# Feeding the MLP's second weight matrix straight from float32 instead of from bfloat16 copies

## The chip, the cores and the metric

One Trainium2 chip, all 8 of its cores; each core works on one of the 8 batch elements and the cores exchange nothing. The metric is the time of one execution on the device in microseconds (us), taken from the slowest core.

A core has five queues of instructions that run beside each other. TensorE (PE) multiplies matrices, VectorE (DVE) and ScalarE (ACT) work elementwise, GpSimd (POOL) does some elementwise work, and SyncE (SP) only starts transfers. Transfers (DMA) are carried out by 16 DMA engines that all queues of the core share. A transfer that changes the number type on its way, here from float32 to bfloat16, is started from POOL in this kernel and goes through its software queue (q0 in the profile); SP and ACT start plain transfers through hardware queues (q1, q10).

## The reference, cut to what matters

Two layers of a token mixer over 2048 latent tokens and 256 context tokens, 1024 features wide. Each layer has this form:

```python
h = modulate(rmsnorm(x, norm1_g[l]), sh1, sc1)        # shifts and scales from silu(c) @ ada_w[l] + ada_b[l]
y, _ = token_mixers(h @ w_in[l], ...)                 # RG-LRU, gated linear attention, mLSTM heads
x = x + g1 * (y @ w_out[l])
x = x + g2 * sq_relu_mlp(modulate(rmsnorm(x, norm2_g[l]), sh2, sc2), mlp_w1[l], mlp_w2[l])

def sq_relu_mlp(h, w1, w2):                           # w1: 1024 x 4096, w2: 4096 x 1024, all float32
    return jnp.square(jax.nn.relu(h @ w1)) @ w2
```

The context stream goes through the same weights in the first layer. At the end the latent tokens are normalised once more and written out.

## The kernel before, in words

Everything that is multiplied is bfloat16, the weights lie in device memory as float32. Per layer there is a **mixing stage** and an **MLP stage**.

The mixing stage (some 545 us of layer 0) runs 30 pieces of work, 6 groups of heads by 5 chunks of tokens, through a software pipeline of 38 steps: `for n in range(NF + LAG + 1)` in each engine's program, NF = 30 and LAG = 7. One step spans several pieces at different depths. On POOL a step issues transfers and does some elementwise products. In layer 0 the steps also work off the rest of the modulation weights `ada_w`, in 40 halves of 256 columns: two halves a step in steps 1 to 14 and one a step in steps 15 to 26. POOL issues a half one step ahead into one of four buffers `AH` (`ada_half`, L1978 to L1982), once PE has finished the half that held the buffer; PE multiplies it at the end of its step (L870). POOL also loads each group's projection weights (`group_weights`, WB0q to WB1g), the gate weights GW of the recurrent heads at step 15, and, one every other step, converts the MLP weights: `mlp_weights` (L1952) reads 2 MB of float32 and writes a bfloat16 copy of 1 MB to device memory, units 0 to 7 (first products, tensor `w1s`) and then units 8 to 15 (second products, tensor `w2s`). In layer 0 these are steps 4 to 34, in layer 1 steps 2 to 32. All of POOL's transfers go through the one software queue in the order of issue.

The MLP stage runs three passes over the tokens: 768 tokens in each, except the last pass of layer 1, which has 512. A pass multiplies units 0 to 7 (`h @ w1`) and then units 8 to 15 (the second products, in four quarters of two units). The units come through a ring of three buffers RING, 1 MB each: unit number i of the whole run goes to buffer i mod 3. SP issues all 96 loads in order (L535 to L550), each after PE has finished the unit that held the buffer (`free`), so PE works on one unit while up to two are loaded or loading. Before the first load of a layer SP waits for all 16 copies (L536). PE waits for the load of each unit at L968 and L982. Between the quarters of a pass PE does the output projection of the next pass's tokens. POOL has no elementwise work in the MLP stage; in the last layer it issues the 16 transfers of finished tokens (L2111). At the start of layer 1 its program waits for the end of layer 0's mixing (`ended`), loads `small`, waits for the last unit of the first products of pass 2 and loads the weights of the recurrent heads (`lru`, five transfers).

Of the kernel before, what the change touches and what calls it, by code (L numbers as in the profile page):

```python
# [14 lines left out]
TC = 256  # L15
# [107 lines left out]
def free(e, old):  # L123
    if old is not None:
        e.wait_ge(*old[0].at(*old[1]))
# [80 lines left out]
def program(counts, strict):  # L206
# [9 lines left out]
    prm_d = din('prm', [DEPTH, 128, NPRM]); fg_d = din('fg', [128, D]); cst_d = din('cst', [128, NCST])  # L216
    out_d = nc.dram_tensor('out', [TL, D], F32, kind='ExternalOutput').ap()
    w1s_d = nc.dram_tensor('w1s', [DEPTH, 8, 128, 8, 512], BF16, kind='Internal').ap()
    w2s_d = nc.dram_tensor('w2s', [DEPTH, 4, 128, 32, 256], BF16, kind='Internal').ap()
    xs_d = nc.dram_tensor('xs', [128, 8, T], F32, kind='Internal').ap()  # L220
    xc_d = nc.dram_tensor('xc', [2, 128, T], F32, kind='Internal').ap()
    xb_d = nc.dram_tensor('xb', [2, 128, T], BF16, kind='Internal').ap()
# [14 lines left out]
    def v3(ap, b):  # L237
        return ap.rearrange('p (a b) -> p a b', b=b)

    def sig(name):  # L240
        return Sig(nc, name, counts, strict)
# [177 lines left out]
    d_w2g = sig('d_w2g'); d_wl = sig('d_wl'); d_w24 = sig('d_w24'); d_gw = [sig('d_gw%d' % i) for i in range(3)]  # L419
    d_wx = [sig('d_wx%d' % i) for i in range(2)]; d_wga = [sig('d_wga%d' % i) for i in range(2)]  # L420
    d_wb = {(i, n): sig('d_wb%d%s' % (i, n)) for i in range(2) for n in 'qkvg'}
    d_wo = sig('d_wo'); d_bg = [sig('d_bg%d' % i) for i in range(DEPTH)]; d_ring = [sig('d_ring%d' % i) for i in range(NR)]
    d_out = [sig('d_out%d' % i) for i in range(2)]
    pe_x = sig('pe_x'); pe_ada = sig('pe_ada'); pe_norm = sig('pe_norm'); pe_lr = sig('pe_lr')
    pe_ga = sig('pe_ga'); pe_mlp = sig('pe_mlp'); pe_fin = sig('pe_fin')
# [8 lines left out]
    def ended(e, l):  # L434

        e.wait_ge(*g_at.at('y', l, NF - 1))
        e.wait_ge(*v_lu.at('y', l, NK - 1))
# [6 lines left out]
    def early(e, l):  # L444

        e.wait_ge(*out_done(l, NF - 6))
        e.wait_ge(*v_at.at('s', l, NG - 1, 1))
# [5 lines left out]
    def h_ready(l, c):  # L453
# [3 lines left out]
        p = [0, 0, 1, 2, 2][c]  # L457
        return a_mlp.at('h1', l - 1, p, 1, 7)

    def last_n(l, p):  # L460
        return len(PASSES[l][p][2]) - 1


    def sync_program(e):
        e.dma_start(out=CST, in_=cst_d).then_inc(*d_cst.landed())
        for l in range(DEPTH):
            e.dma_start(out=PRM[:, l, :], in_=prm_d[l]).then_inc(*d_prm.landed(l))
        e.dma_start(out=CCT, in_=cc_d).then_inc(*d_cc.landed())
        for it in range(NCH):
            if it >= 3:  # L470
                e.wait_ge(*pe_x.at(it - 3, 1))
            src = ctx_d[it * 128:(it + 1) * 128, :] if it < 2 else x_d[(it - 2) * 128:(it - 1) * 128, :]
            e.dma_start(out=ST[it % 3], in_=src).then_inc(*d_st[it % 3].landed(it))
        e.wait_ge(*v_load.at('x', NCH - 1, 1))
        for k in KORDER:
            e.dma_start(out=xs_d[:, k, :], in_=XL[:, k, :]).then_inc(*(d_xk if k > 4 else d_xs if k > 0 else d_x0).landed(k))
        ring = Slots()
        unit = 0
        for l in range(DEPTH):
            for a in range(2):  # L480
                for c, (t0, n, _) in enumerate(CHUNKS):
                    e.wait_ge(*v_ga.at('cv', l, a, c, 3))
                    e.dma_start(out=xc_d[a, :, t0:t0 + n], in_=XC[a][:, t0:t0 + n]).then_inc(*d_xc.landed(l, a, c))

            def inputs(k):
                a, d, u, c, i = unit_of(k)
                t0, n, _ = CHUNKS[c]
                if k >= 2:
                    e.wait_ge(*g_lu.at('b', l, k - 2))
                e.dma_start(out=LXS[k % 2][:, 0:n], in_=xc_d[a, :, t0:t0 + n]).then_inc(*d_lx[k % 2].landed(l, k))  # L490

            def gate_inputs(k):
                a, d, u, c, i = unit_of(k)
                t0, n, _ = CHUNKS[c]
                if k >= 1:
                    e.wait_ge(*pe_lu.at('i', l, k - 1))
                e.dma_start(out=LXB[:, 0:n], in_=xb_d[a, :, t0:t0 + n]).then_inc(*d_lb.landed(l, k))

            def forward_out(k):
                a, d, u, c, i = unit_of(k)  # L500
                t0, n, _ = CHUNKS[c]
                e.wait_ge(*v_lu.at('h', l, k))
                e.dma_start(out=hf_d[a, :, t0:t0 + n], in_=LE[k % 2][:, 0:n]).then_inc(*d_hs[k % 2].landed(l, k))

            def forward_in(k):
                a, d, u, c, i = unit_of(k)
                t0, n, _ = CHUNKS[c]
                f = same_chunk(k)
                e.wait_ge(*d_hs[f % 2].at(l, f))
                if k == 5:  # L510
                    e.wait_ge(*out_done(l, 14))
                elif k == 15:
                    e.wait_ge(*pe_at.at('g', l, NF - 1))
                if before_in_slot(k) is not None:
                    e.wait_ge(*g_lu.at('n', l, before_in_slot(k)))
                e.dma_start(out=held(l, k), in_=hf_d[a, :, t0:t0 + n]).then_inc(*d_hl[k % 2].landed(l, k))

            e.wait_ge(*d_xc.at(l, 1, 4))
            e.wait_ge(*d_xb.at(l, 1, 4))
            lru_room(e, l)  # L520
            e.wait_ge(*pe_at.at('mb', l))
            gate_inputs(0)
            inputs(0)
            inputs(1)
            gate_inputs(1)
            for k in range(NK + 1):
                if 0 <= k - 1 and unit_of(k - 1)[1] == 0:
                    forward_out(k - 1)
                if k < NK and unit_of(k)[1] == 1:
                    forward_in(k)  # L530
                if k + 2 < NK:
                    gate_inputs(k + 2)
                    inputs(k + 2)

            early(e, l)  # L535
            e.wait_ge(*d_bg[l].at(NU - 1))  # L536
            for p in range(len(PASSES[l])):
                ns = len(PASSES[l][p][2])
                for u in range(NU):
                    i = unit % NR  # L540
                    if p == 0 and u == NR - 1:
                        e.wait_ge(*v_lu.at('y', l, NK - 1))
                    if u < 8:
                        free(e, ring.swap(i, pe_mlp, 'w1', l, p, 4 * u + 3, ns - 1))
                        e.dma_start(out=v3(RING[i], 512), in_=w1s_d[l, u]).then_inc(*d_ring[i].landed(l, p, u))
                    else:
                        q, h = (u - 8) // 2, (u - 8) % 2
                        free(e, ring.swap(i, pe_mlp, *(('w2', l, p, q) if h == 0 else ('o', l, p, 2 * q + 1, ns - 1))))
                        e.dma_start(out=v3(RING[i], 256), in_=w2s_d[l, q, :, h * 16:(h + 1) * 16, :]).then_inc(*d_ring[i].landed(l, p, u))
                    unit += 1  # L550
        e.wait_ge(*d_out[0].at(2, 2))
        e.wait_ge(*d_out[1].at(2, 3))


    def tensor_program(e):
# [48 lines left out]
        for l in range(DEPTH):  # L604
# [357 lines left out]
            for p, (p0, pn, subs) in enumerate(passes):  # L962
# [14 lines left out]
                for q in range(4):  # L977
                    for f in range(32):
                        u = 8 + 2 * q + f // 16
                        i = (sum(len(PASSES[m]) for m in range(l)) + p) * NU + u  # L980
                        if f % 16 == 0:
                            e.wait_ge(*d_ring[i % NR].at(l, p, u))  # L982
                        for kt in range(2):
                            for s, (t0, n, _) in enumerate(subs):
                                b = 4 + kt * 2 + s
# [947 lines left out]
    def gpsimd_program(e):  # L1933
        def cols(w, c0, n=128):
            return w[:, c0:c0 + n].rearrange('(k p) f -> p k f', p=128)
# [13 lines left out]
            for i, n in enumerate('qkvg'):  # L1949
                e.dma_start(out=WB[g % 2][n], in_=cols(win_d[l], c0 + 384 * i)).then_inc(*d_wb[g % 2, n].landed(l, g))  # L1950

        def mlp_weights(l, us):  # L1952
            for u in us:
                if u < 8:
                    e.dma_start(out=w1s_d[l, u], in_=cols(w1_d[l], u * 512, 512)).then_inc(*d_bg[l].landed(u))
                else:
                    q, h = (u - 8) // 2, (u - 8) % 2
                    e.dma_start(out=w2s_d[l, q, :, h * 16:(h + 1) * 16, :],
                                in_=wm2_d[l][h * 2048:(h + 1) * 2048, q * 256:(q + 1) * 256].rearrange('(f p) c -> p f c', p=128)).then_inc(*d_bg[l].landed(u))

        def ada(js):
            for j in js:
# [20 lines left out]

        for l in range(DEPTH):
            if l > 0:
                ended(e, l - 1)
                small(l)
                e.wait_ge(*pe_mlp.at('w1', l - 1, 2, 31, 1))
                lru(l)
                e.wait_ge(*pe_mlp.at('o', l - 1, 2, 7, 1))  # L1990
                group_weights(l, 2)
                group_weights(l, 3)
# [65 lines left out]
            for n in range(NF + LAG + 1):  # L2058
# [9 lines left out]
                if l == 0:  # L2068
                    for j in range(len(HALVES)):
                        if half_step(j) - 1 == n:  # L2070
                            ada_half(j)
                n0 = 4 if l == 0 else 2
                if n % 2 == 0 and n0 <= n <= n0 + 2 * NU - 2:
                    mlp_weights(l, [(n - n0) // 2])
                if 0 <= n - 2 < NF and not is_gla(n - 2):
                    weight_columns(n - 2)
                if 0 <= on - 1 < NF and is_gla(on - 1) and n < K0:
# [26 lines left out]
            if l == DEPTH - 1:  # L2104
                e.wait_ge(*v_mlp.at('xo', l, 0, 7, last_n(l, 0)))
                e.dma_start(out=FG, in_=v3(fg_d, 128)).then_inc(*d_fg.landed())
                for p, (p0, pn, _) in enumerate(PASSES[l]):
                    for j in range(pn // 128):
                        r0 = p0 - TC + j * 128
                        e.wait_ge(*v_fin.at('y', p, j))  # L2110
                        e.dma_start(out=v3(out_d[r0:r0 + 128, :], 128), in_=OT[j % 2]).then_inc(*d_out[j % 2].landed(p, j))  # L2111

    with nc.Block() as block:
        block.tensor(tensor_program)
# [44 lines left out]
```

## Time and profile before

| | |
|---|---|
| median of 3 runs | 2318.57 us (2318.07 to 2324.84) |
| the profiled execution's own time | 2324.07 us |
| its span, slowest core (core 5) | 2322.5 us |
| spans of cores 0 to 7 | 2314.6, 2305.2, 2306.6, 2320.0, 2297.5, 2322.5, 2297.3, 2309.1 us |
| busy on core 5: PE, DVE, ACT, POOL | 86%, 48%, 48%, 19% |
| share of 16 DMA engines: q0 (from POOL), q1 (from SP), q10 (from ACT) | 30.8%, 19.5%, 3.1% |

The span runs from the first to the last instruction of one core; the 1.6 us between span and time lie around it. The page cuts the span into 40 slices of 58 us. Slices 3 to 11 hold the mixing stage of layer 0, 12 to 21 its MLP stage, then the same of layer 1 from slice 22 and 30 on. A wait is put down to what came last; "issue" is time for which the profile shows no reason. PEclk is the clock that TensorE was granted, as a share of 2.4 GHz.

### The profile page before, as it was taken

The page shows a single profiled execution, that of the slowest core. Times are in us where ns is not written, and L with a number is a line of the kernel's source. Part 1 is how long each engine was busy: PE and PEld are TensorE (multiplying, and loading weights), DVE is VectorE, ACT ScalarE, POOL GpSimd, SP SyncE. Part 2 cuts the span into 40 slices and gives each one's busy share as a digit, 9 for nine tenths or more (in the row PEclk, how much of TensorE's full clock was granted, in tenths as well). Part 3 has the DMA queues.
Part 4 walks back from the last instruction along what each step waited for, and adds up shares of the span by engine and source line. Part 5 has one row for each costly group of instructions (what it writes and reads, how often), then busy time and mean ns, then how long its engine had stood idle before and what let it go on. Part 6 is the DMA issues. An engine that isn't in the chain of part 4 may idle for free.

```text
span 2322.5 us, 44521 instructions; the slowest of 8 cores (2297.3 to 2322.5 us)
## 1 busy us (share of the span) xinstructions
PE 2001.0 (86%) x15198; PEld 1176.4 (51%) x15198; DVE 1125.3 (48%) x1904; ACT 1108.4 (48%) x2168; POOL 446.0 (19%) x489
## 2 busy tenths in 40 slices
PE   4688788888469999999996989998855999999995
PEld 3345445545236566666653445655523566665542
DVE  5655554677644224424502556668764432541432
ACT  3747557867533124314503478887763321430321
POOL 1113223565510000000001112347451000000000
PEclk9789889989579999999998899999857999999998
DMA  8999999974722224424255444675452222352352
GB/s 194 250 138 125 131 117 122 145 111 84 181 74 91 91 73 154 155 73 145 91 128 91 98 55 55 92 118 100 83 155 95 91 92 73 109 168 87 127 182 73
DMA packets 214393, 268.23 MB, mean 115 GB/s; under 512 B 69216, under 2 KB 174752, under 8 KB 200864
## 3 DMA queue, kind: packets, MB, share of 16 engines
q0 software_dynamic: 166512, 89.62, 30.8%
q1 hardware_dynamic: 38304, 148.51, 19.5%
q10 hardware_dynamic: 9360, 27.26, 3.1%
q8 instruction: 130, 2.13, 0.4%
q14 instruction: 87, 0.71, 0.1%
HBM read 304.63 MB, written 72.61 MB: 162 GB/s over the span
## 4 chain that ended last, share of the span: by engine, by line
PE 70%; ACT 7%; DVE 7%; issue 6%; DMA 6%; POOL 3%; DVEq 0%; ACTq 0%; POOLq 0%; SPq 0%
PE psum L563 44%; PE psum L990 20%; DMA AH<-ada_w 3%; ACT BUF L1479 1%; DMA ST<-x 1%; PE psum L777 1%; DVE GSC L1015 1%; DVE LE L1026 1%; DMA GW<-gatew 1%; ACT LR L1479 1%; ACT H L1479 1%; ACT LE L1479 1%; PE psum L805 1%; DVE GPL L1026 1%; POOL LRS L2056 1%
## 5 line engine op out<-in xcount | busy, mean ns | idle before, releaser
L563 PE MATMUL psum<-H,RING 128*128 128x384 bf16 (+2 forms) x2816 | 481.2, 334 | 21.8 <-ACT H L1479 21.8
L563 PEld LDWEIGHTS psum<-H,RING 128*128 128x128 bf16 x2816 | 277.1, 98 | 221.0 <-issue 29.6
L990 PE MATMUL psum<-A1Y,RING 128*128 128x384 bf16 (+2 forms) x2112 | 359.3, 331 | 6.2 <-DVE XT L1023 6.2
L1023 DVE SCALAR_TENSOR_TENSOR XT<-psum,MOD,XT 128x384 f32<-128x384 f32 (+2 forms) x176 | 104.3, 625 | 466.2 <-PE psum L990 403.4
L1479 ACT ACTIVATE TM<-psum 128x384 f32<-128x384 f32 (+2 forms) x352 | 175.9, 500 | 299.8 <-PE psum L563 154.3
L990 PEld LDWEIGHTS psum<-A1Y,RING 128*128 128x128 bf16 x2112 | 206.2, 98 | 156.8 <-issue 11.5
L1015 DVE TENSOR_TENSOR A1Y<-TM 128x384 bf16<-128x384 f32 (+2 forms) x264 | 149.5, 570 | 191.5 <-ACT TM L1479 191.1
L1015 DVE TENSOR_TENSOR GSC<-psum,CB 128x1024 bf16<-128x1024 f32 x108 | 131.6, 1218 | 88.6 <-PE psum L757 67.6
L1479 ACT ACTIVATE H<-XT 128x384 bf16<-128x384 f32 (+2 forms) x88 | 42.5, 525 | 268.1 <-DVE XT L1023 268.1
L563 PE MATMUL psum<-BUF,WO 128*128 128x384 bf16 (+2 forms) x704 | 125.2, 341 | 8.2 <-DVE BUF L1023 8.2
L990 PE MATMUL psum<-A1X,RING 128*128 128x384 bf16 (+2 forms) x704 | 121.7, 331 | 0.0
L2111 POOL DMA_DIRECT2D out<-LASTB x16 | 13.5, 847 | 523.1 <-DVE LASTB L1023 453.5
L2034 POOL TENSOR_TENSOR BUF<-GZ,GRS 128x512 bf16<-128x512 f32 (+1 forms) x60 | 78.6, 1310 | 181.4 <-ACT GRS L1479 158.9
L1023 DVE SCALAR_TENSOR_TENSOR TN<-XT,A,RS 128x384 f32<-128x384 f32 (+2 forms) x136 | 80.3, 622 | 44.2 <-ACT RS L1479 22.5
L563 PEld LDWEIGHTS psum<-BUF,WO 128*128 128x128 bf16 x704 | 70.6, 101 | 61.4 <-issue 14.5
L1942 POOL DMA_DIRECT2D W<-w_in x2 | 1.8, 887 | 511.1 <-PE psum L563 511.1
L990 PEld LDWEIGHTS psum<-A1X,RING 128*128 128x128 bf16 x704 | 68.9, 98 | 48.9
L1026 DVE TENSOR_TENSOR_SCAN GPL<-RST,GPL 128x512 f32<-128x512 bf16 (+1 forms) x60 | 66.0, 1141 | 46.5 <-ACT GPL L1479 46.5
L1015 DVE TENSOR_TENSOR A1X<-TM 128x384 bf16<-128x384 f32 (+2 forms) x88 | 49.8, 570 | 57.1 <-ACT TM L1479 56.8
L1479 ACT ACTIVATE BUF<-psum 128x512 bf16<-128x512 f32 (+1 forms) x80 | 43.1, 554 | 60.3 <-PE psum L563 59.8
L1226 DVE TENSOR_TENSOR_SCAN GS<-GU,GDF 128x1152 bf16<-128x1152 f32 (+1 forms) x24 | 63.8, 2698 | 12.2 <-ACT GU L1479 12.2
L2027 POOL TENSOR_TENSOR MH<-MT 128x256 f32<-128x256 f32 x54 | 49.6, 919 | 92.3 <-DVE MT L1015 90.0
(227 smaller groups left out, 3325.4 us busy)
## 6 DMA issues: line engine op xcount, KB each, us to landing
RING<-w1s SPq DMA_DIRECT2D x48, 1024.0 KB, 5.9
RING<-w2s SPq DMA_DIRECT2D x48, 1024.0 KB, 5.1
AH<-ada_w POOLq DMA_DIRECT2D x40, 512.0 KB, 16.5
w1s<-mlp_w POOLq DMA_DIRECT2D x16, 1024.0 KB, 14.9
w2s<-mlp_w POOLq DMA_DIRECT2D x16, 1024.0 KB, 13.4
XT<-xs ACTq DMA_DIRECT2D x5, 3072.0 KB, 14.4
xs<-XL SPq DMA_DIRECT2D x8, 1152.0 KB, 20.7
xs<-XT ACTq DMA_DIRECT2D x3, 3072.0 KB, 13.5
```

The source lines that it names most:

```text
L563: inst = e.matmul(out, lhsT=lhsT, rhs=rhs, start=(i == 0), stop=(i == len(pairs) - 1))
L777: e.matmul(psum[hs, b * 512 + j * 128:b * 512 + (j + 1) * 128], lhsT=v3(GS[gi % 2][d][:, 0:64 * NCH], NCH)[hs, :, sl - 1], rhs=GQD[gi % 2] ...
L805: e.matmul(ps((5 + h) * 512 + (j * 2 + d) * 65, 65), lhsT=QC[gi % 2][hs, tok], rhs=v3(GS[gi % 2][d], NCH)[hs, :, sl - 1], start=False, sto ...
L990: inst = e.matmul(ps(b * 512, n), lhsT=v3(RING[i % NR], 256)[:, f % 16, kt * 128:(kt + 1) * 128], rhs=a1t(l, f, t0 - p0, n), start=(f == 0 ...
L1015: return e.tensor_tensor(out=out, in0=in0, in1=in1, op=op)
L1023: return e.scalar_tensor_tensor(out=out, in0=in0, scalar=sc, in1=in1, op0=op0, op1=op1)
L1026: return e.tensor_tensor_scan(out=out, data0=d0, data1=d1, initial=init, op0=ALU.mult, op1=ALU.add)
L1226: e.tensor_tensor_scan(out=GS[gi % 2][d][:, 0:m * NCH], data0=GU[d][:, 0:m * NCH], data1=GDF[d][:, 0:m * NCH], initial=0.0, op0=ALU.add, o ...
L1479: return e.activation(out=out, in_=in_, func=func, **kw)
L2027: e.tensor_tensor(out=MH[n % 2][:, 2 * p:2 * p + 2].rearrange('p t h f -> p h t f'), in0=t[:, :, :, 0, :], in1=t[:, :, :, 1, :], op=ALU.ad ...
L2034: e.tensor_tensor(out=Y[:, gi + 2, t0:t0 + w], in0=GZ[n % 2][:, 0:w], in1=GRS[:, 0:w], op=ALU.mult).then_inc(*g_at.up('y', l, n))
L2056: e.tensor_tensor(out=LRS[:, 0:w], in0=LRS[:, 0:w], in1=held(l, k), op=ALU.mult).then_inc(*g_lu.up('n', l, k))
```

## The change

The copy `w2s` is gone. POOL now loads units 8 to 15 itself, from the float32 weights straight into the ring with conversion on the way, in every pass: 48 loads through the software queue in place of 16 conversions through it and 48 loads from SP. They have semaphores of their own (`d_rw`). The order of the ring and what each load waits for stay; the list is made once by `ring_order` and each of the two queues picks its own units from it. SP keeps units 0 to 7 and waits only for the 8 copies of `w1s`. These are made in steps 18 to 32 in both layers. POOL's loads for layer 1 (`small`, `lru`) move in among its ring loads, and in the last layer the finished tokens are sent from SP, between its ring loads.

```diff
+    def ring_order():
...
+        for l in range(DEPTH):
+            for p in range(len(PASSES[l])):
+                ns = len(PASSES[l][p][2])
+                for u in range(NU):
+                    if u < 8:
+                        old = ring.swap(unit % NR, pe_mlp, 'w1', l, p, 4 * u + 3, ns - 1)
+                    else:
+                        q, h = (u - 8) // 2, (u - 8) % 2
+                        old = ring.swap(unit % NR, pe_mlp, *(('w2', l, p, q) if h == 0 else ('o', l, p, 2 * q + 1, ns - 1)))
+                    out.append((l, p, u, unit % NR, old))
...
             early(e, l)
-            e.wait_ge(*d_bg[l].at(NU - 1))
...
-                    else:
-                        q, h = (u - 8) // 2, (u - 8) % 2
-                        free(e, ring.swap(i, pe_mlp, *(('w2', l, p, q) if h == 0 else ('o', l, p, 2 * q + 1, ns - 1))))
-                        e.dma_start(out=v3(RING[i], 256), in_=w2s_d[l, q, :, h * 16:(h + 1) * 16, :]).then_inc(*d_ring[i].landed(l, p, u))
-                    unit += 1
+            e.wait_ge(*d_bg[l].at(7))
+            for m, p, u, i, old in ring_order():
+                if m != l or u > 7:
+                    continue
+                if p == 0 and u == NR - 1:
+                    e.wait_ge(*v_lu.at('y', l, NK - 1))
+                free(e, old)
+                e.dma_start(out=v3(RING[i], 512), in_=w1s_d[l, u]).then_inc(*d_ring[i].landed(l, p, u))
+                if l == DEPTH - 1 and p > 0 and u > 2:
+                    finished_tokens(p - 1, u - 3)
+                    if u == 7:
+                        finished_tokens(p - 1, 5)
...
-                            e.wait_ge(*d_ring[i % NR].at(l, p, u))
+                            e.wait_ge(*d_rw[i % NR].at(l, p, u))
...
+        def weights_in(l, p, u, i, old):
+            if u < 8:
+                return
+            free(e, old)
+            q, h = (u - 8) // 2, (u - 8) % 2
+            e.dma_start(out=v3(RING[i], 256),
+                        in_=wm2_d[l][h * 2048:(h + 1) * 2048, q * 256:(q + 1) * 256].rearrange('(f p) c -> p f c', p=128)).then_inc(*d_rw[i].landed(l, p, u))
+
+        def mlp_weights(l, u):
+            e.dma_start(out=w1s_d[l, u], in_=cols(w1_d[l], u * 512, 512)).then_inc(*d_bg[l].landed(u))
...
-                n0 = 4 if l == 0 else 2
-                if n % 2 == 0 and n0 <= n <= n0 + 2 * NU - 2:
-                    mlp_weights(l, [(n - n0) // 2])
+                if n % 2 == 0 and 18 <= n <= 32:
+                    mlp_weights(l, (n - 18) // 2)
...
+            else:
+                ended(e, l)
+                small(l + 1)
+            for m, p, u, i, old in ring_order():
+                if m == l and (p, u) not in ((0, 0), (0, 1)):
+                    weights_in(m, p, u, i, old)
+                    if l < DEPTH - 1 and (p, u) == (2, 10):
+                        e.wait_ge(*pe_mlp.at('w1', l, 2, 31, 1))
+                        lru(l + 1)
```

## Rows read from the trace of the kernel before

**Rows 1.** Page part 2: busy share of the 16 DMA engines, 40 slices.

```profile
DMA  8999999974722224424255444675452222352352
```

**Rows 2.** Chain of waits, core 5: start us, length us, what.

```profile
301.16 18.48 DMA AH<-ada_w
774.44 20.80 PE psum L990 x128
2252.29 13.56 PE psum L990 x62
2267.49 13.56 PE psum L990 x62
```

**Rows 3.** Windows, core 5: busy PE PEld DVE ACT POOL, clock, DMA, GB/s.

```profile
193.00:272.00 79.00, 62.11 (x740) 38.32 (x737) 45.52 (x70) 47.01 (x95) 21.21 (x23) 0.89 1.16 127
272.00:350.00 78.00, 62.77 (x759) 38.99 (x756) 40.81 (x56) 44.67 (x87) 22.61 (x25) 0.87 1.02 123
1352.00:1419.00 67.00, 58.40 (x610) 34.95 (x606) 42.09 (x60) 48.80 (x100) 11.36 (x12) 0.95 0.47 64
1419.00:1475.00 56.00, 53.01 (x613) 33.18 (x605) 38.97 (x45) 44.27 (x87) 15.21 (x18) 1.00 0.53 70
```

**Rows 4.** Waits of PE, core 5, 145:193, 193:272, 272:350, 350:410: us, times, longest.

```profile
PE psum L563 <- DMA AH<-ada_w: 5.5, 2, 3.4
...
PE psum L563 <- DMA AH<-ada_w: 7.0, 2, 4.1
...
PE psum L563 <- DMA AH<-ada_w: 8.7, 3, 3.9
...
PE psum L563 <- DMA GW<-gatew: 1.9, 1, 1.9
```

**Rows 5.** Timeline of POOL, core 5: start us, us, instruction.

```profile
183.58 0.89 POOL L1955 DMA_DIRECT2D w1s<-mlp_w  x1
...
408.01 1.15 POOL L1958 DMA_DIRECT2D w2s<-mlp_w  x1
...
601.46 1.18 POOL L1958 DMA_DIRECT2D w2s<-mlp_w  x1
```

**Rows 6.** DMA of core 5: queue and issues, 200:300, then 549:570.

```profile
q0 software_dynamic: 22052, 11.72, 104.3%
AH<-ada_w POOLq DMA_DIRECT2D x12, 512.0 KB, 18.9
...
w2s<-mlp_w POOLq DMA_DIRECT2D x1, 1024.0 KB, 8.9
```

**Rows 7.** Waits of PE on core 4, 145:350.

```profile
PE psum L563 <- DMA AH<-ada_w: 2.3, 2, 2.1
```

**Rows 8.** Timeline of SP, core 4, then core 5: ring loads.

```profile
605.29 116.72 SPq L545 DMA_DIRECT2D RING<-w1s  x8
...
625.98 117.65 SPq L545 DMA_DIRECT2D RING<-w1s  x8
```

**Rows 9.** Spans and granted clocks of the cores.

```profile
core 4: 2297.5 us, clock 0.926
core 5: 2322.5 us, clock 0.919
```

**Rows 10.** w2s copies, all; the one at 579.5; two AH at 173.0.

```profile
L1958 POOL DMA_DIRECT2D w2s<-mlp_w x16: 1143/1192/1208, 408.0 to 1688.5; - x16
...
DMA to landing us min/median/max: 29.5/29.5/29.5
...
DMA to landing us min/median/max: 5.8/6.7/7.6
```

**Rows 11.** Timeline at the end, core 5; then one DMA group.

```profile
2318.38 0.84 POOL L2111 DMA_DIRECT2D out<-LASTB  x1 [4.08 <-DVE LASTB L1023]
...
xc<-XC SPq DMA_DIRECT2D x16, 256.0 KB, 2.2
```

**Rows 12.** Landing of Wga, core 5, 1130:1175.

```profile
DMA to landing us min/median/max: 7.1/7.6/8.2
```

More of the change, by code:

```diff
@@ L218, in program @@
     w1s_d = nc.dram_tensor('w1s', [DEPTH, 8, 128, 8, 512], BF16, kind='Internal').ap()
-    w2s_d = nc.dram_tensor('w2s', [DEPTH, 4, 128, 32, 256], BF16, kind='Internal').ap()
     xs_d = nc.dram_tensor('xs', [128, 8, T], F32, kind='Internal').ap()
@@ L421, in program @@
     d_wb = {(i, n): sig('d_wb%d%s' % (i, n)) for i in range(2) for n in 'qkvg'}
-    d_wo = sig('d_wo'); d_bg = [sig('d_bg%d' % i) for i in range(DEPTH)]; d_ring = [sig('d_ring%d' % i) for i in range(NR)]
+    d_wo = sig('d_wo'); d_bg = [sig('d_bg%d' % i) for i in range(DEPTH)]; d_ring = [sig('d_ring%d' % i) for i in range(NR)]; d_rw = [sig('d_rw%d' % i) for i in range(NR)]
     d_out = [sig('d_out%d' % i) for i in range(2)]
@@ L458, in h_ready @@
         return a_mlp.at('h1', l - 1, p, 1, 7)
+    def ring_order():
+        ring = Slots()
+        out, unit = [], 0
+        for l in range(DEPTH):
[8 more added lines that the diff above has]
+                    out.append((l, p, u, unit % NR, old))
+                    unit += 1
+        return out
     def last_n(l, p):
@@ L476, in sync_program @@
             e.dma_start(out=xs_d[:, k, :], in_=XL[:, k, :]).then_inc(*(d_xk if k > 4 else d_xs if k > 0 else d_x0).landed(k))
-        ring = Slots()
-        unit = 0
         for l in range(DEPTH):
@@ L533, in sync_program, with finished_tokens @@
                     inputs(k + 2)
+            def finished_tokens(p, j):
+                r0 = PASSES[l][p][0] - TC + j * 128
+                e.wait_ge(*v_fin.at('y', p, j))
+                e.dma_start(out=v3(out_d[r0:r0 + 128, :], 128), in_=OT[j % 2]).then_inc(*d_out[j % 2].landed(p, j))
             early(e, l)
-            e.wait_ge(*d_bg[l].at(NU - 1))
[L537 to L545, printed above, removed]
-                    else:
-                        q, h = (u - 8) // 2, (u - 8) % 2
-                        free(e, ring.swap(i, pe_mlp, *(('w2', l, p, q) if h == 0 else ('o', l, p, 2 * q + 1, ns - 1))))
-                        e.dma_start(out=v3(RING[i], 256), in_=w2s_d[l, q, :, h * 16:(h + 1) * 16, :]).then_inc(*d_ring[i].landed(l, p, u))
-                    unit += 1
+            e.wait_ge(*d_bg[l].at(7))
[10 more added lines that the diff above has]
+                        finished_tokens(p - 1, 5)
+            if l == DEPTH - 1:
+                for j in range(PASSES[l][2][1] // 128):
+                    finished_tokens(2, j)
         e.wait_ge(*d_out[0].at(2, 2))
@@ L1950, in group_weights @@
                 e.dma_start(out=WB[g % 2][n], in_=cols(win_d[l], c0 + 384 * i)).then_inc(*d_wb[g % 2, n].landed(l, g))
[L1952 to L1959, printed above, removed]
+        def weights_in(l, p, u, i, old):
[7 more added lines that the diff above has]
+            e.dma_start(out=w1s_d[l, u], in_=cols(w1_d[l], u * 512, 512)).then_inc(*d_bg[l].landed(u))
         def ada(js):
@@ L1985, in gpsimd_program @@
             if l > 0:
[L1986 to L1989, printed above, removed]
                 e.wait_ge(*pe_mlp.at('o', l - 1, 2, 7, 1))
@@ L2106, in gpsimd_program @@
                 e.dma_start(out=FG, in_=v3(fg_d, 128)).then_inc(*d_fg.landed())
[L2107 to L2111, printed above, removed]
+            else:
[7 more added lines that the diff above has]
+                        lru(l + 1)
     with nc.Block() as block:
```

## The prediction, made before the changed kernel was run

> **What bounds the kernel now.** I read the page's slices first. The 16 DMA engines stand at 8 and 9 tenths in the first nine slices and at 2 to 5 in nearly all the others [rows 1]: only the mixing stage of layer 0, where the halves of ada_w and the conversions share POOL's software queue, is short of transfers. The chain of waits agrees. In that stretch it runs through loads of AH, one of them 18.48 us long, while in the MLP stage it is plain PE work: 20.80 us for 128 matmuls, so 10.4 us for a unit of 64. In the last pass a quarter of two units starts every 2267.49 - 2252.29 = 15.2 us, so 7.6 us a unit [rows 2].
>
> Then the windows, five steps of the pipeline in each. Steps 5 to 9 and 10 to 14 of layer 0 take 79 and 78 us, with a DMA share over 1 and a granted clock of 0.89 and 0.87. The same steps of layer 1, which have the conversions but no ada_w, take 67 and 56 us with a share of 0.47 and 0.53 and a clock of 0.95 and 1.00 [rows 3]. Some of the difference is PE's own work on ada_w. What is lost to late loads, the waits of PE tell: 5.5 us for AH in steps 0 to 4, 7.0 in steps 5 to 9, 8.7 in steps 10 to 14, and 1.9 for GW right after [rows 4]. The first conversion is issued at 183.58, the last of w1s before the first of w2s at 408.01 [rows 5]. Both waits in steps 0 to 4 are for loads issued before 183.58, so no conversion is to blame for them.
>
> Core against core gives a second measure. On core 4 the same waits from 145 to 350 sum to 2.3 us in place of 21.2 [rows 7, 4], its ring starts at 605.29 and not at 625.98 [rows 8], and its span is 2297.5 against 2322.5 [rows 9]. So 20.7 of the 25.0 us between these cores are there when the MLP stage of layer 0 begins. The slowest core sets the time, and it is slow because of the stretch in which the change takes transfers away.
>
> **The change part by part.** My sum is made on core 5, whose execution took 2324.07 us.
>
> *Steps 4 to 16 of layer 0 lose their conversions.* From 200 to 300 us the software queue wrote 11.72 MB in 22052 packets [rows 6]. In 100 us, six steps, there are three conversions, 3.15 MB, so some 8.5 MB of it stay, which at the same rate are 73 us of traffic in 100: the queue falls idle between bursts, and AH no longer lands behind a conversion. I count the waits for AH in steps 5 to 14 and the one for GW as gone: 7.0 + 8.7 + 1.9 = 17.6 us. Shorter stalls should also lift the clock, since the two stretches with the longest of them are granted 0.89 and 0.87; core 4 arrives 20.7 us earlier in all. I take 20 between these two. Bounds: what comes late next are the elementwise engines that feed the keys and decays, so the gain could be half, 10; and if the steps fell to layer 1's pace it would be (79 - 67) + (78 - 56) = 34, too much, as PE's ada_w work stays.
>
> *Steps 18 to 32 of both layers.* In layer 0 there was a conversion at each even step here, and there is one after: nothing. The one at step 34 (601.46, [rows 5]) goes, and SP's wait for the copies ends earlier, but SP issues its first ring load at 625.98 only after the last inputs of the recurrent heads [rows 8]. In layer 1 the eight conversions of steps 2 to 16 go, from a stretch at half the DMA's capacity where I found no wait of PE for a transfer: nothing. POOL's issue is 0.89 for a w1s and 1.19 us for a w2s [rows 5, 10], and some late steps wait for POOL's products: 8 x 0.3 in each layer beside other work, of which I take 1 us off (0 to 4).
>
> *Units 8 to 15 through the software queue.* A unit's load may start when the third unit back is done and must have landed two units later: 2 x 10.4 = 20.8 us, or 15.2 us in the last pass. Such a load does not stand in the trace of before. The nearest rows: a w2s copy, which reads the same 1 KB pieces, landed in 8.9 us when it had the queue to itself [rows 6]; two AH halves, 1 MB in the same 512-byte pieces into the same memory, landed 5.8 to 7.6 us after issue [rows 10]. The far end is the copy that landed after 29.5 us behind other traffic [rows 10]. I take 8.9, as in the MLP stage nothing else goes through this queue: no cost in the five passes of 768 tokens, with 11.9 us to spare. In the last pass a unit is used up every 7.6 us, and the saturated queue wrote 11.72 MB in 100 us, so 1.05 MB in 9.0 us: a backlog of 1.4 us a unit over the last five units is 7 us, against 15.2 - 8.9 = 6.3 to spare. I take +1 (0 to 7).
>
> *lru among the ring loads.* Its five loads go in front of unit 11 of pass 2 in layer 0. Before, the last of them landed 8.2 us after its issue [rows 12]. 8.9 + 8.2 = 17.1 us is within 20.8: nothing; if unit 11 is late, some 4 us once.
>
> *Finished tokens from SP.* In each of the two passes they share with ring loads, the token block that SP waits for is ready about when the next unit may be loaded; a unit loaded a few us late has a window of two units: nothing. At the very end, POOL issues the last block at 2318.38 and the span ends 4.1 us later [rows 11]; a smaller store from SP took 2.2 us [rows 11]. I take 1 off (0 to 1.9).
>
> Sum: -20 - 1 + 1 - 1 = -21, from 2324.07 to 2303. The profiled execution lies 5.5 us above the median of 2318.57, so a median run probably has less of these waits to lose. What they can't go below I take from core 4: 2297.5 + 1.6 outside the span, with -1 + 1 - 1 from the other edits, is 2298. A core that starts its ring like core 4 and goes on like core 5 (1696.5 us against 1692.2, from [rows 8, 9]) ends at 2302. Between 2298 and 2303 I say **2300 us**, 0.8% faster than the median.
>
> **The rivals.**
>
> *The loads were hidden anyway, or another wait takes their place.* AH is used at the end of a step, and behind it the same step waits for keys and decays. If those simply wait longer when AH is early, half of the 20 us or less comes back and the time is 2309 to 2319. For it: layer 1's steps stand at 67 and 56 us and not lower. Against it: core 4 has no such waits, the same work, and is 20.7 us ahead [rows 7, 8]. Chance 0.12.
>
> *The ring runs dry.* If eight cores drawing float32 at once made a load land in 29.5 us, three buffers would give a unit every (29.5 + 10.4) / 3 = 13.3 us in place of 10.4, and (29.5 + 7.6) / 3 = 12.4 in place of 7.6: 40 x 2.9 + 8 x 4.8 = 154 us in all, so about 2454 us. It decides from 20.8 us of landing on; at 23 us it is (23 + 10.4) / 3 = 11.1, 40 x 0.7 = 28 and in the last pass 8 x 2.6 = 21, together more than the gain: 2300 + 49 = 2349. For it: in layer 0's mixing AH, half as large, took 18.9 us at the median [rows 6]. Against it: there up to five transfers stood in the queue, and here a unit brings 1.05 MB per 10.4 us, 101 MB per ms, under the 117 that the saturated queue moved. Another way to the same place would be a POOL that can't write its descriptors while DVE works. The rows speak against it: the 16 issues of w2s took 1143 to 1208 ns, hardly any spread [rows 10], with DVE busy two thirds of the time in the steps just before half of them (38.97 of 56 us, [rows 3]). The Trainium skill has the mechanism (SBUF — State Buffer, "Who interferes with whom"): vector instructions in a two-port mode hold the port pair that POOL needs for descriptors, which transfers from SP never meet. By that rule the loads that move from SP to POOL could become late, and the time would be that of this rival. Chance of the rival, by either way, 0.10.
>
> *More than the waits.* Less traffic also speeds the recurrent heads' inputs, and the granted clock rises from 0.88 to layer 1's 0.95 over 160 us: another 10 us, so below 2289. Chance 0.05.
>
> **How the numbers follow.** My forecast, 2300 with its own range of 2289 to 2311, has 0.73. The upper end of the range reaches into the first rival, to 2314; the lower, 2288, takes in the gain of 34 only in part. A measurement of this kernel can tell about 0.3%, 7 us, from no change, so faster means below 2311.6 and slower above 2325.5. Faster: 0.73 + 0.05 = 0.78. No change: 0.12. Slower: 0.10.
>
> **What would show it.** In the changed kernel: PE's waits for AH from step 5 on near zero on every core, and the ring's first load near 605 us on the slowest; the spans of the cores within some 10 us of each other; the DMA share of layer 0's first steps below 1. In the MLP stage the L990 pieces still 20.80 us without waits for RING between them, and loads of RING from POOL landing in 8 to 13 us. I am wrong if PE waits for RING in the second products, if AH still lands in 15 us or more at the median with the steps as long as before, or if a gain in layer 0 is given back after 626 us.

## The result, and the profile after

The changed kernel is faster: its runs stand at 0.9904 of those of before (95% interval 0.9884 to 0.9925), some 22 us of 2320. The medians of 20 runs each, 2305.35 and 2324.4 us, hold executions in which one die was slowed, and this ratio and those below leave such executions out. The changed kernel's profiled execution took 2310.74 us and is the slowest of the 14 that are left (2292.63 to 2310.74), so its slowest core shows what still goes wrong.

The page first: the slices of DMA, and the groups of DMA issues with their size and median landing; the last line is that of AH on the page of before.

```profile
DMA  9998879974522644754496211365562274376495
...
RING<-w1s SPq DMA_DIRECT2D x48, 1024.0 KB, 4.9
RING<-mlp_w POOLq DMA_DIRECT2D x48, 1024.0 KB, 9.3
AH<-ada_w POOLq DMA_DIRECT2D x40, 512.0 KB, 10.4
w1s<-mlp_w POOLq DMA_DIRECT2D x16, 1024.0 KB, 16.3
...
AH<-ada_w POOLq DMA_DIRECT2D x40, 512.0 KB, 16.5
```

The 40 loads of AH land in 10.4 us at the median, in place of 16.5 on the slowest core of before. In the stretch of [rows 6], 200 to 300 us, the median is 12.9 us on core 1 where core 5 had 18.9, and the software queue writes 8.98 MB (forecast: 8.5). The new loads land in 9.3. Windows of core 1, now the slowest, with the columns of [rows 3]: steps 5 to 9, 10 to 14, 20 to 24 and 25 to 29 of layer 0.

```profile
188.00:260.00 72.00, 64.19 (x734) 39.80 (x732) 45.24 (x69) 46.64 (x94) 17.93 (x21) 0.88 0.87 98
260.00:324.00 64.00, 58.92 (x752) 38.14 (x746) 40.51 (x54) 44.68 (x87) 20.18 (x23) 0.95 0.86 100
384.00:465.00 81.00, 64.73 (x660) 38.88 (x658) 44.98 (x73) 54.97 (x108) 39.29 (x50) 0.92 0.95 124
465.00:541.00 76.00, 61.70 (x580) 37.38 (x579) 53.99 (x89) 53.24 (x105) 41.81 (x43) 0.89 0.60 90
```

Steps 5 to 14 take 72 and 64 us where [rows 3] had 79 and 78; the DMA share there fell from 1.16 and 1.02 to 0.87 and 0.86, and the clock of the second stretch rose from 0.87 to 0.95. But steps 20 to 24 took 81 us on this core. The waits of PE on it, from 100 to 420 and from 384 to 620, name the larger part of it:

```profile
PE psum L583 <- DMA AH<-ada_w: 3.8, 1, 3.8
...
PE psum L583 <- DMA LXB<-xb: 14.1, 4, 6.3
```

The 21.2 us for AH [rows 4] are 3.8, in a single wait, and 14.1 us for LXB, the input of the recurrent heads that SP loads, have come up later (4.4 us on core 5 of before, from 410 to 626). The waits for ACT's GSQ, 8.2 us there, are 16.7 here. So this core starts its ring at 619.51, and the fastest, core 2, at 590.54 (timeline of SP on core 1, then core 2; [rows 8] had 605.29 and 625.98):

```profile
619.51 117.99 SPq L563 DMA_DIRECT2D RING<-w1s  x8
...
590.54 116.74 SPq L563 DMA_DIRECT2D RING<-w1s  x8
```

The MLP stage is as it was. The chain of waits of core 1, then POOL's issues of the new loads on it (ns, min, median, max):

```profile
768.31 20.80 PE psum L1010 x128
789.11 10.40 PE psum L583 x64
799.51 20.80 PE psum L1010 x128
...
L1977 POOL DMA_DIRECT2D RING<-mlp_w x48: 1140/1140/1158, 748.2 to 2262.9; - x48
```

Quarters of 20.80 us without a gap, as in [rows 2].

For all cores I put the stretches into a table, each core's times counted from its own first instruction: mean over eight cores of the time between POOL's copies of GDF, which come every five steps in layer 0, then from the ring's first product to layer 1's first such copy, and from layer 1's first ring product to the end, one profiled execution for each line (after and after_again are the same kernel). The last four lines are from the experiments.

| us | steps 5-9 | 10-14 | 15-19 | 20-24 | 25-29 | MLP of layer 0 | last stretch |
|---|---|---|---|---|---|---|---|
| before | 77.6 | 72.9 | 59.8 | 73.6 | 70.7 | 668.9 | 530.0 |
| after | 69.9 | 63.2 | 57.6 | 80.3 | 72.1 | 669.0 | 529.0 |
| after_again | 70.2 | 61.2 | 57.7 | 73.9 | 68.9 | 668.2 | 529.1 |
| early_copies | 74.0 | 73.8 | 59.0 | 71.8 | 68.7 | 668.4 | 528.9 |
| all_direct | 70.0 | 62.3 | 52.8 | 71.4 | 69.3 | 668.7 | 532.4 |
| layer0_direct | 69.9 | 61.8 | 52.8 | 70.8 | 69.3 | 669.4 | 528.8 |

### The profile page after: what moved, and what is told of

Same layout as the page of the kernel before. It is cut to its first block, busy times and chain, and to the rows that moved or that the text cites. A ratio compares the mean times of both kernels' runs of the same rounds, so it can differ in the third digit from the quotient of the medians.

```text
span 2309.2 us, 44505 instructions; the slowest of 8 cores (2282.7 to 2309.2 us)
## 1 busy us (share of the span) xinstructions
PE 1994.8 (86%) x15198; PEld 1175.5 (51%) x15198; DVE 1123.6 (49%) x1904; ACT 1108.3 (48%) x2168; POOL 467.4 (20%) x505
## 4 chain that ended last, share of the span: by engine, by line
PE 73%; ACT 7%; DVE 6%; DMA 6%; issue 6%; POOL 2%; DVEq 0%; ACTq 0%; SPq 0%; POOLq 0%
PE psum L583 45%; PE psum L1010 20%; DMA hf<-LE 2%; DMA LXB<-xb 2%; ACT BUF L1499 1%; PE psum L797 1%; DMA ST<-x 1%; ACT H L1499 1%; ACT LR L1499 1%; PE psum L805 1%; DVE GPL L1046 1%; DVE LE L1046 1%; PE psum L825 1%; PE psum L777 1%; DVE GSC L1035 1%
## 5 line engine op out<-in xcount | busy, mean ns | idle before, releaser
L1977 POOL DMA_DIRECT2D RING<-mlp_w x48 | 54.8, 1142 | 1001.1 <-PE psum L583 662.7
L583 PEld LDWEIGHTS psum<-BUF,WO 128*128 128x128 bf16 x704 | 69.9, 99 | 59.9 <-issue 12.3
L1010 PEld LDWEIGHTS psum<-A1X,RING 128*128 128x128 bf16 x704 | 68.9, 98 | 48.9
L1499 ACT ACTIVATE BUF<-XT 128x384 bf16<-128x384 f32 (+2 forms) x48 | 21.8, 513 | 89.6 <-DVE XT L1043 89.0
## 6 DMA issues: line engine op xcount, KB each, us to landing
AH<-ada_w POOLq DMA_DIRECT2D x40, 512.0 KB, 10.4
```

The source lines that it names most:

```text
L583: inst = e.matmul(out, lhsT=lhsT, rhs=rhs, start=(i == 0), stop=(i == len(pairs) - 1))
L1010: inst = e.matmul(ps(b * 512, n), lhsT=v3(RING[i % NR], 256)[:, f % 16, kt * 128:(kt + 1) * 128], rhs=a1t(l, f, t0 - p0, n), start=(f == 0 ...
L1499: return e.activation(out=out, in_=in_, func=func, **kw)
L1977: e.dma_start(out=v3(RING[i], 256), in_=wm2_d[l][h * 2048:(h + 1) * 2048, q * 256:(q + 1) * 256].rearrange('(f p) c -> p f c', p=128)).the ...
```

## The experiments

Two questions: is it the conversions' absence from steps 4 to 16 that pays, and what made steps 20 to 24 slow in the profile after?

**early_copies.** The changed kernel with the w1s copies at their old steps:

```diff
-                if n % 2 == 0 and 18 <= n <= 32:
-                    mlp_weights(l, (n - 18) // 2)
+                n0 = 4 if l == 0 else 2
+                if n % 2 == 0 and n0 <= n <= n0 + 14:
+                    mlp_weights(l, (n - n0) // 2)
```

> The changed kernel with the copies of w1s at their old steps (4 to 18 in layer 0, 2 to 16 in layer 1), so one part of the change alone: the second products come from float32 and steps 20 to 34 have no conversion. If the gain comes from steps 4 to 16 being free of conversions, as predicted, the waits for AH return: steps 5 to 14 of layer 0 take about 150 us again (133 in the changed kernel, means of the cores), while steps 20 to 24 need 74 or less; ratio to the kernel before 0.995 to 1.000. If the gain comes from the second products' copies being gone wherever they stood, the ratio stays at 0.990 or falls below.

Measured: ratio 0.9955 (0.9935 to 0.9974). Steps 5 to 14 take 147.8 us again, steps 20 to 24 fell to 71.8. On the slowest core, core 4, from 140 to 350 us:

```profile
PE psum L583 <- DMA AH<-ada_w: 13.0, 5, 4.3
```

So the waits for AH come with the conversions in these steps. Moving the same eight copies of a layer from the early to the late steps, 0.9955 to 0.9904, is worth some 12 us. The rest of the change, above all that this kernel makes no copy in the late steps, is worth some 10.

**swap_before.** The kernel before, w2s copied first and w1s last (one index in the call, `u = ((n - n0) // 2 + 8) % NU`, and SP waits for the last of w1s).

> The kernel before, with the order of its 16 copies turned round: w2s in steps 4 to 18 (layer 0), w1s in steps 20 to 34. In the changed kernel steps 20 to 24 of layer 0 took 80.3 us in place of 73.6 (mean of eight cores), with PE waiting for LXB. Theory A, the kind of copy: w1s moves larger pieces than w2s, and SP's small loads land later behind them, so here steps 20 to 24 rise to about 80 and the whole is some 7 us slower, ratio 1.003. Theory B, the cores in step: in the changed kernel all cores come to step 20 within 8 us of each other (24 us before) and draw at the same time, whatever the copy is; here they stay apart, so steps 20 to 24 stay near 74 and the ratio is 1.000.

Measured: 0.9999 (0.9977 to 1.0022); steps 20 to 24 at 75.9 us.

**pieces.** The changed kernel with each w1s copy in two of half the columns:

```diff
-            e.dma_start(out=w1s_d[l, u], in_=cols(w1_d[l], u * 512, 512)).then_inc(*d_bg[l].landed(u))
+            for h in range(2):
+                e.dma_start(out=w1s_d[l, u][:, :, h * 256:(h + 1) * 256], in_=cols(w1_d[l], u * 512 + h * 256, 256)).then_inc(*d_bg[l].landed(u, h))
```

> The changed kernel, each w1s copy issued as two of half the columns, so in pieces as large as w2s had them (1 KB read, 512 bytes written); POOL issues 16 instead of 8 transfers in these steps of a layer. Theory A (larger pieces hold up SP's small loads): steps 20 to 24 of layer 0 fall from 80 to about 74, LXB lands in about 5 us again in place of 8, ratio to the kernel before 0.987. Theory B (the cores draw in step): they stay at 80, ratio 0.990, or up to 0.994 through the 8 additional issues of 0.9 us in each layer.

Measured: 0.9893 (0.9866 to 0.992), the interval over that of the changed kernel; steps 20 to 24 at 74.8 us. Alone this would have spoken for theory A. It needed a second look at the changed kernel itself:

**after_again.**

> The changed kernel once more, for a second profile of its steps 20 to 24 in layer 0, beside the two kernels that follow. If the 80.3 us of the first profile (mean of eight cores) are its own, 78 to 82 again with LXB late on most cores; if they were the chance of one execution, about 75. Ratio to the kernel before 0.990.

Measured: 0.9893 (0.9858 to 0.9929), steps 20 to 24 at 73.9 us. The 80.3, as a mean of eight cores, did not come back: they were the chance of one execution, and both theories had been made to explain it.

**all_direct.** No copies. POOL loads all 96 units from float32, the first three of a layer after `ended`:

```diff
-            if u < 8:
-                return
             free(e, old)
+            if u < 8:
+                e.dma_start(out=v3(RING[i], 512), in_=cols(w1_d[l], u * 512, 512)).then_inc(*d_rw[i].landed(l, p, u))
+                return
```

> No copies at all: POOL loads units 0 to 7 of each pass from float32 too, all 96 loads through the software queue; SP only sends the finished tokens. Predicted by the sums so far: steps 5 to 14 of layer 0 stay at 133 us, steps 20 to 24 fall from 80 to 74 or less, and a unit that lands in 9 us has 20.8 us in the MLP stage; the first loads are issued some 20 us later than SP does it, some 40 us ahead of their use. Ratio to the kernel before about 0.985. Rival: the MLP stage now draws twice the bytes in every unit, the 3 MB load of XT from ACT falls among them, and PE waits for RING: 5 to 20 us given back, ratio 0.990 or above.

Measured: 0.9847 (0.9818 to 0.9877), as forecast. Steps 15 to 19 fell too, from 57.6 to 52.8 us, which was not forecast. In the last stretch 3.4 us went the other way; PE's waits for RING on core 5 from 2100 to 2280:

```profile
PE psum L1001 <- DMA RING<-mlp_w: 3.7, 1, 3.7
```

Four kernels now tell what copies cost, by where they stand in layer 0's mixing. Without the early ones the kernel gains 22 us if late ones are made (1 to 0.9904) and 25 if none are (0.9955 to 0.9847). Without the late ones it gains 10 us beside early copies (1 to 0.9955) and 13 without them (0.9904 to 0.9847). The other edits are in these differences too, among them layer 1's copies and, in all_direct, POOL's loading of units 0 to 7.

**direct_w1copies, direct_w2copies.** all_direct with eight copies in steps 18 to 32 that nobody reads, of w1s or of w2s:

> The kernel without copies (all_direct), with the 8 copies of w1s issued in steps 18 to 32 of both layers all the same and read by nobody: only their traffic is added. all_direct took 71.4 us in steps 20 to 24 of layer 0. Both theories: up to about 80 as in the changed kernel, ratio 0.987 to 0.990. If it stays near 72, the copies are not what holds these steps up.

> The same, with 8 copies of the w2s kind (1 KB read, 512 bytes written) in steps 18 to 32 in place of the w1s ones, as many bytes. Theory A, the kind of copy: steps 20 to 24 at 74, as in the kernel before, 6 us under the run with w1s copies. Theory B, the cores in step: no less than with w1s copies, since the cores come to step 20 together here too.

Measured: 0.9923 (0.9897 to 0.9949) and 0.9911 (0.9882 to 0.994); steps 20 to 24 at 73.1 and 73.5 us, steps 15 to 19 at 57.8 and 57.9. The kind of copy makes no difference that these runs show: theory A falls. Either kind costs 8 to 9 us in steps 15 to 29 of the mean core and 0.006 to 0.008 of the whole. The expectation had only "up to about 80" and "stays near 72"; what came lies between, and the copies do hold these steps up. Theory B, that all eight cores come in step, isn't borne out either, since 73 is not 80. What the executions do show is a pattern within pairs of neighbouring cores. Steps 20 to 24 in us, core by core:

| | cores 0, 1 | 2, 3 | 4, 5 | 6, 7 |
|---|---|---|---|---|
| after | 79.6, 81.2 | 72.2, 82.7 | 85.3, 83.1 | 74.6, 84.0 |
| after_again | 79.6, 70.7 | 69.9, 78.1 | 78.4, 71.1 | 73.6, 69.8 |
| pieces | 77.1, 71.4 | 79.1, 71.1 | 76.6, 71.8 | 80.1, 71.3 |
| direct_w1copies | 75.8, 70.5 | 76.0, 69.9 | 76.8, 70.6 | 75.2, 70.0 |
| direct_w2copies | 76.5, 70.7 | 80.9, 72.7 | 71.7, 70.9 | 70.5, 74.0 |

In 19 of these 20 pairs the slower core is the one that had reached step 5 later; in the profiles of extra1 and extra2 below, with the same mixing stage, in 8 of 8. It takes the copies: in all_direct and layer0_direct the cores of a pair differ by 1.1 us at most. And it takes cores that are near each other: in the profile of before three pairs come to step 20 some 18 to 20 us apart and differ by 0.6 to 1.3 us, while in the fourth, 6 us apart, the later core is slower by 6.4. In that of swap_before, with 9 to 18 us between the cores of a pair, the later core is the slower one in 2 of 4. In after_again core 0 passes step 15 at 327.95 and step 25 at 465.60, core 1 at 321.65 and 451.39 (timeline of POOL on core 0, then core 1), and core 0 alone of the two waits for LXB between 380 and 480 (the last line):

```profile
327.95 2.22 POOL L2028 COPY GDF<-GDC 128x1152 f32<-128x1152 f32 x2
465.60 3.19 POOL L2028 COPY GDF<-MDG 128x1170 f32<-128x1170 f32 x2
...
321.65 2.23 POOL L2028 COPY GDF<-GDC 128x1152 f32<-128x1152 f32 x2
451.39 3.19 POOL L2028 COPY GDF<-MDG 128x1170 f32<-128x1170 f32 x2
...
PE psum L583 <- DMA LXB<-xb: 6.7, 1, 6.7
```

In that window the slower core of each pair in after_again waits for LXB, 3.0 to 6.7 us, and no other core does; in all_direct none does. So the core that lags while both draw is held up further. The Trainium skill (HBM Reference, "Specifications (TRN2)") says that the two cores of a domain share its memory bandwidth, which would fit. That the sharing is the cause no run here shows, since all cores run one program.

**layer0_direct.** No copies in layer 0; in layer 1 w1s is copied in steps 2 to 16 and SP loads units 0 to 7 (the edit of all_direct, with `l == 0` as its condition).

> No copies in layer 0 (as all_direct); in layer 1 the w1s copies are made in steps 2 to 16, where PE waits for no transfer, and SP loads units 0 to 7 from them, as in the changed kernel. all_direct lost 3.4 us in its last stretch (532.4 us against 529.0) and has PE wait 3 us for RING there. If that is the queue in the short last pass, this kernel gets it back: last stretch 529, mixing of layer 1 at most 1 us longer, ratio 0.983 to 0.985. Rival: the 3.4 us come from elsewhere and the ratio is 0.985 or above.

Measured: 0.9832 (0.9805 to 0.9859), median 2282.67 us, the fastest of all; last stretch 528.8 us. PE's waits for RING on its slowest core, from 640 to the end:

```profile
PE psum L1011 <- DMA RING<-mlp_w: 0.6, 1, 0.6
```

The intervals of this kernel and all_direct overlap, so that it is faster than all_direct is not shown; both beat the changed kernel.

**extra1, extra2.** How near to dry is the ring? One or two more conversions, of the same megabyte and into device memory, ahead of each load:

```diff
+            for r in range(1):   # 2 in extra2
+                e.dma_start(out=w2x_d[r, (l * 3 + p) * 8 + u - 8],
+                            in_=wm2_d[l][h * 2048:(h + 1) * 2048, q * 256:(q + 1) * 256].rearrange('(f p) c -> p f c', p=128)).then_inc(*d_wx2.landed(l, p, u, r))
             e.dma_start(out=v3(RING[i], 256),
```

> The changed kernel with one more conversion of the same 1 MB into device memory ahead of each of the 48 loads of second products on POOL's queue, read by nobody: the traffic of these loads doubled. By the prediction's margin (9 us of landing, 20.8 us allowed): a load now lands in 15 us, PE waits for RING nowhere in the five passes of 768 tokens (stretch from the first ring product to the next mixing stage stays at 669 us), and only the last pass, with 7.6 us for a unit, pays: some 15 to 20 us. Ratio to the kernel before about 0.998. By the rival (the ring is nearly dry): landing beyond 20.8 us in every pass and over 60 us lost.

> The same with two more conversions ahead of each load, so three times the traffic. By the prediction's margin: a load lands in 21 us or more and takes about as long as 2 units, so each pass now pays; at 18 us a unit against 10.4, eight units need 144 us where 83 us of products, up to 31 us of output projection and 15 us of lead stand: 15 to 45 us a pass, 100 to 200 us in all, ratio 1.03 to 1.08. By the rival of the prediction a landing of 29.5 us was priced at 154 us.

Measured: extra1 1.0997 (1.0971 to 1.1023), 2544.98 to 2555.34 us in the three executions that the ratio takes; extra2 3007.53 and 3020.94 us in its two lowest, beside 2316.74 to 2321.32. Both forecasts by the margin failed, by far; what came in extra1 is what its text gives the rival, landing beyond 20.8 us and over 60 us lost. extra1's waits of PE from 640 on, the landing of its ring loads, and its software queue from 720 to 800 us in slices of 2 us (core 6):

```profile
PE psum L1012 <- DMA RING<-mlp_w: 202.2, 36, 18.9
...
RING<-mlp_w POOLq DMA_DIRECT2D x48, 1024.0 KB, 35.9
...
GB/s 21 0 0 0 18 174 139 95 111 129 133 139 140 142 119 111 102 116 121 125 148 126 133 119 105 101 128 123 147 119 118 115 122 107 121 144 124 128 106 122
...
q0 software_dynamic: 17072, 8.68, 102.0%
```

The queue starts some 9 us into this window, so 8.68 MB in 71 us are 122 GB/s. It goes on like that: from 728 to 868 us it wrote the 16.78 MB of one pass, 120 GB/s. A single load in the changed kernel is faster (core 1, 740 to 760, slices of half a microsecond, first the tail of a load from SP):

```profile
GB/s 393 426 295 16 0 0 0 0 0 0 0 0 0 0 0 0 0 0 0 0 68 117 133 191 201 198 199 199 198 220 187 148 60 12 0 0 0 0 0 0
```

It reaches some 198 GB/s and is through in 7 us, 150 GB/s on the whole. My 15 us for two in a row took the rate of such a load. At 122 GB/s a unit and its double take 2.10 MB / 122 GB/s = 17.2 us, against 10.4 us of products, so the queue never empties and a load waits behind others: two such pairs, 4.19 MB, would be 34 us at this rate, near the 35.9 measured. The MLP of layer 0 went from 669 to 774 us, 35 us a pass. Why the queue is slower when it is never empty is open. Writing to device memory is not enough, as a copy of before landed in 8.9 us [rows 6]; nor are two loads in a row, as core 2 of the changed kernel kept 179 to 222 GB/s from 942 to 951 us with a second load right behind the first. That the eight cores slow one another is left as a reading that no run with fewer cores tests.

## Why the prediction was right, and where it was not

- *The waits for AH.* Forecast 17.6 to 20.7 us, taken 20. Steps 5 to 14 lost 17.4 us on the mean core (19.1 in after_again), the slowest core of each profile 20.1 (156.5 to 136.4). early_copies brings them back. Right in kind, and in size within its bounds of 10 to 34. But the waits that name AH are only part of it: from 190 to 420 us they went from 2.3 to 19.6 us a core, 11.4 in the mean, to 0 to 3.6, 1.1 in the mean. The other 7 us of the 17.4 are not in waits for AH; the prediction had added 2.4 us to its 17.6, with the clock as a reason. How the 7 us divide no run shows. (In [rows 1] it is the first eight slices that stand at 8 and 9 tenths, not nine.)
- *Steps 18 to 32: nothing.* Right for the mean of two executions: steps 15 to 29 sum to 204.1 before and to 210.0 and 200.5 after, and layer 1's mixing from its first copy of GDF to its first ring product takes 437.5 us before and 436.0 and 436.6 after. But nothing is the difference of two costs: the eight copies of layer 0 are not free there, as direct_w1copies and direct_w2copies show. The prediction did not price them, as they stay.
- *The floor from core 4* was wrong. I took 2297.5 us as what a core without waits for AH needs. The faster core of each pair now ends at 2275.5 to 2280.2 in after_again: steps 5 to 14 of core 4 took 143.6 us before, of the same core 130.0 after, so the conversions cost this core far more than its 2.3 us of direct waits. On the other side, the other core of each pair loses 4 to 9 us in steps 20 to 24, and the slowest core sets the time. The two misses offset each other, so it is luck that 2300 came out so near the median of the 14 executions, 2298.1. It shows in the signs, too: the spans of the cores lie 26.5 us apart in the first profile and 17.5 in the second, not some 10, and the ring of the slowest core starts at 619.51 and 603.07, where 605 was named.
- *Units 8 to 15 through the software queue.* Forecast: landing in 8.9 us, no cost, 1 us in the last pass. Landing 9.3 us at the median, the MLP of layer 0 at 669.0 for 668.9, waits for RING of up to 2.8 us on core 4 in the last pass. Right. The 11.9 us to spare were not: they were worked out from a load by itself. For traffic that doesn't stop, the other measure counts, which I had put under the rival only: 101 GB/s wanted against the 117 of [rows 6] and the 120 to 122 of extra1, so at 122 GB/s 8.6 us for a unit that has 10.4. The changed kernel wants less than 101 on the whole, as the output projection stands between the quarters: core 1 issues the eight loads of a pass from 748.2 to 842.0 us, 8.4 MB in some 103 us with the last landing, or 81 GB/s.
- *The ring runs dry* did not happen, but with twice the traffic it does, and its formula holds there: with a landing of 35.9 us it gives 40 x 5.03 + 8 x 6.9 = 256 us, and extra1's median of 2549.13 us in the three executions lies 251 above 2298.1. With extra2's 51.8 us it gives 511, where 709 to 723 were lost. What I had wrong is how the landing grows: 15 us expected for two in a row.
- *DVE holding POOL's descriptors up* didn't show: the 48 issues took 1140 to 1158 ns on core 1.
- *lru among the ring loads* and *the finished tokens from SP*: the MLP of layer 0 is unchanged, the last stretch is 1.0 us shorter. As forecast.

## What to carry to other kernels

Before a conversion is hidden "beside" other work, ask which stage still has transfer time to give: here eight conversions a pass cost nothing in the MLP stage of layer 0, in each of three passes, and eight in its late mixing steps 8 to 9 us. A load's margin is to be taken at the rate of a queue that never empties, with all cores at work, not from a load that ran alone, and a copy made to save later bytes may not be worth making at all. One profiled execution can make an effect that a second one doesn't have: profile again before a theory is built on it.

## What the runs showed of the hardware

A single conversion of 1.05 MB from float32 to bfloat16 wrote up to some 198 GB/s and was through in 7 us (after, core 1); a software queue that never emptied wrote 120 to 122 GB/s (extra1, core 6), with all eight cores at work in both. In 19 of 20 pairs of neighbouring cores the one that was behind lost more time in steps 20 to 24, where copies run on both; the cause is open.
